# A hybrid decoder layer on eight cores: VectorE works through two channel blocks of the convolution and the recurrence together

## The edit

`dve_conv` and `dve_recur` now take a pair of blocks. The convolution does tap k of both blocks before tap k + 1 of either, then both casts; the recurrence does both multiplications, both scans, both output products. Both blocks of a pair are done in one step of the order: blocks 0 and 1 of either in the step that block 0 had, convolution blocks 2 and 3 in the step that block 3 had, recurrence blocks 2 and 3 in the step that block 2 had. The other step of each pair stays as an empty one.

```diff
-    def dve_conv(n, t):
-        q = 4 * n + t
-        cw = VC["conv_w"] + 4 * t
-        DVE.wait_ge(S["l_xc"], q + 1)
+    def dve_conv(n, t0):
+        pair = (t0, t0 + 1)
         for k in range(3):
-            if k:
-                DVE.wait_ge(S["l_cv"], 3 * q + k)
-            DVE.scalar_tensor_tensor(out=xc[:, t, :], ...).then_inc(S["l_cv"], 1)
-        DVE.wait_ge(S["l_cv"], 3 * (q + 1))
-        if n:
-            DVE.wait_ge(S["mix_mm"], 8 * n)
-        DVE.tensor_copy(xcb[:, t, :], xc[:, t, :]).then_inc(S["l_xcb"], 1)
+            for t in pair:
+                q = 4 * n + t
+                cw = VC["conv_w"] + 4 * t
+                if k:
+                    DVE.wait_ge(S["l_cv"], 6 * (q // 2) + 2 * k - 1 + t % 2)
+                else:
+                    DVE.wait_ge(S["l_xc"], q + 1)
+                DVE.scalar_tensor_tensor(out=xc[:, t, :], ...).then_inc(S["l_cv"], 1)
+        for t in pair:
+            q = 4 * n + t
+            DVE.wait_ge(S["l_cv"], 6 * (q // 2) + 5 + t % 2)
+            if n:
+                DVE.wait_ge(S["mix_mm"], 8 * n)
+            DVE.tensor_copy(xcb[:, t, :], xc[:, t, :]).then_inc(S["l_xcb"], 1)
...
-    def dve_recur(n, t):
...
+    def dve_recur(n, t0):
+        pair = (t0, t0 + 1)
+        for t in pair:
+            q = 4 * n + t
+            DVE.wait_ge(S["l_mu"], q + 1)
+            DVE.wait_ge(S["l_g1"], q + 1)
+            DVE.tensor_tensor(out=ig[t % 2][:], in0=ig[t % 2][:], in1=mu[t % 2][:], op=ALU.mult).then_inc(S["l_g2"], 1)
+        for t in pair:
+            q = 4 * n + t
+            DVE.wait_ge(S["l_g2"], q + 1)
+            if n % 4:
+                DVE.wait_ge(S["l_last"], q - 3)
+            DVE.tensor_tensor_scan(out=mu[t % 2][:], data0=aa[t % 2][:], data1=ig[t % 2][:],
+                                   initial=hlast[:, t:t + 1] if n % 4 else 0.0, ...).then_inc(S["l_h"], 1)
+        for t in pair:
+            q = 4 * n + t
+            DVE.wait_ge(S["l_h"], q + 1)
+            DVE.tensor_tensor(out=l_y32[:, t, :], in0=mu[t % 2][:], in1=GG[:, t, :], op=ALU.mult).then_inc(S["r_y"], 1)
+            DVE.tensor_copy(hlast[:, t:t + 1], mu[t % 2][:, NT - 1:NT]).then_inc(S["l_last"], 1)
...
         dve_conv(n, 0)
         yield
-        dve_conv(n, 1)
         yield
...
+        yield
         dve_conv(n, 2)
-        yield
-        dve_conv(n, 3)
...
         dve_recur(n, 0)
         yield
-        dve_recur(n, 1)
         yield
...
         dve_recur(n, 2)
         yield
-        dve_recur(n, 3)
         yield
```

More of the change, by code:

```diff
@@ L1044, in dve_norm @@
         yield
-    def dve_conv(n, t):
-        q = 4 * n + t
-        cw = VC["conv_w"] + 4 * t
-        DVE.wait_ge(S["l_xc"], q + 1)
+    def dve_conv(n, t0):
+        pair = (t0, t0 + 1)
         for k in range(3):
-            if k:
-                DVE.wait_ge(S["l_cv"], 3 * q + k)
-            DVE.scalar_tensor_tensor(out=xc[:, t, :], in0=XL[:, t, 1 + k:1 + k + NT], scalar=vecs[:, cw + k:cw + k + 1],
-                                     in1=xc[:, t, :], op0=ALU.mult, op1=ALU.add).then_inc(S["l_cv"], 1)
-        DVE.wait_ge(S["l_cv"], 3 * (q + 1))
-        if n:
-            DVE.wait_ge(S["mix_mm"], 8 * n)
-        DVE.tensor_copy(xcb[:, t, :], xc[:, t, :]).then_inc(S["l_xcb"], 1)
+            for t in pair:
[5 more added lines that the diff above has]
+                    DVE.wait_ge(S["l_xc"], q + 1)
+                DVE.scalar_tensor_tensor(out=xc[:, t, :], in0=XL[:, t, 1 + k:1 + k + NT], scalar=vecs[:, cw + k:cw + k + 1],
+                                         in1=xc[:, t, :], op0=ALU.mult, op1=ALU.add).then_inc(S["l_cv"], 1)
+        for t in pair:
[4 more added lines that the diff above has]
+            DVE.tensor_copy(xcb[:, t, :], xc[:, t, :]).then_inc(S["l_xcb"], 1)
     def dve_states(n, j):
@@ L1117, in dve_decay @@
                           op1=ALU.max).then_inc(S["l_m2"], 1)
-    def dve_recur(n, t):
[L1120 to L1132, removed]
+    def dve_recur(n, t0):
[11 more added lines that the diff above has]
+            DVE.tensor_tensor_scan(out=mu[t % 2][:], data0=aa[t % 2][:], data1=ig[t % 2][:],
+                                   initial=hlast[:, t:t + 1] if n % 4 else 0.0, op0=ALU.mult, op1=ALU.add).then_inc(S["l_h"], 1)
+        for t in pair:
[3 more added lines that the diff above has]
+            DVE.tensor_copy(hlast[:, t:t + 1], mu[t % 2][:, NT - 1:NT]).then_inc(S["l_last"], 1)
     def dve_glu(n, m0):
```

## What the kernel has to compute

```python
h = layer_norm(x, ln_in_g, ln_in_b)
z = h @ w_in
u_s5, x_lru, gate_lru = z[..., :512], z[..., 512:1024], z[..., 1024:]
y_s5 = s5_mixer(u_s5, ...)                       # 32 groups of a 64-dim complex diagonal state, GLU
# RG-LRU branch, the one that the change touches:
xc = conv_b + sum(xp[:, k:k + seq] * conv_w[k] for k in range(4))      # causal, depthwise
r  = sigmoid(blockdiag(xc, w_a) + b_a)
ig = sigmoid(blockdiag(xc, w_x) + b_x)
a  = exp(-8 * r * softplus(-lam))
mult = sqrt(1 - a ** 2)
h_t = a_t * h_(t-1) + mult_t * ig_t * xc_t       # linear recurrence along the sequence
y_lru = h_t * gelu(gate_lru)
y = concat(rms_norm(y_s5), rms_norm(y_lru))
h = LN(alpha * h + y @ w_mix_out)
h = LN(alpha * h + CrossAttn(h, LN(mem)))        # 4 heads, 256 memory tokens
h = LN(alpha * h + relu(h @ w_ff1) ** 2 @ w_ff2)
```

## The kernel as it stood

| | before |
|---|---|
| time, median of 3 runs | 1966.34 us (1965.61 to 1966.51) |
| profiled execution, span of the slowest core (core 6) | 1960.6 us |
| spans of the cores | 1950.0 to 1960.6 us |
| mean granted TensorE clock by core | 0.957 to 0.965 |
| TensorE busy | 1733.0 us, 88% of the span |
| VectorE busy | 1421.2 us, 72% |
| ScalarE busy | 1061.5 us, 54% |
| convolution taps, 96 operations | 71.9 us busy, 749 ns each |
| recurrence scans, 24 with a carried state and 8 without | 30.8 and 9.8 us busy, 1284 and 1225 ns each |

### Its profile

One profiled execution on the slowest core, in us unless ns is written; L12 is line 12 of the kernel. 1 busy time (PEld: TensorE's weight loads), 2 busy tenths in 40 slices (PEclk: granted clock), 3 DMA queues, 4 the chain that ended last, 5 costly groups with the idle time before them and its releaser, 6 DMA issues.

```text
span 1960.6 us, 30081 instructions; the slowest of 8 cores (1950.0 to 1960.6 us)
## 1 busy us (share of the span) xinstructions
PE 1733.0 (88%) x9340; PEld 811.5 (41%) x9340; DVE 1421.2 (72%) x2486; ACT 1061.5 (54%) x1730; POOL 159.2 (8%) x293
## 2 busy tenths in 40 slices
PE   3948774699699999999999999999899999999996
PEld 1733232244344444444444454344444443444442
DVE  6786658865778687776887788768886797664444
ACT  6755454654356556556466555654655565344332
POOL 0220011002200011001100110010100010000000
PEclk9869997899899999999999999999999999999998
DMA  8677875578988755466646664565547653634351
GB/s 169 183 204 151 214 247 163 150 227 228 244 202 272 240 203 191 151 210 230 227 172 215 225 220 169 176 231 207 191 132 265 205 200 145 230 117 169 129 193 65
DMA packets 84665, 380.39 MB, mean 194 GB/s; under 512 B 10272, under 2 KB 22816, under 8 KB 50080
## 3 DMA queue, kind: packets, MB, share of 16 engines
q1 hardware_dynamic: 71328, 336.78, 50.0%
q0 software_dynamic: 13184, 41.70, 11.9%
HBM read 330.99 MB, written 70.25 MB: 205 GB/s over the span
## 4 chain that ended last, share of the span: by engine, by line
PE 61%; DVE 18%; issue 8%; DMA 7%; ACT 5%; DVEq 0%; POOL 0%; SPq 0%; ACTq 0%; POOLq 0%
PE bank L509 24%; PE bank L743 11%; PE bank L490 5%; PE bank L491 4%; PE bank L670 3%; PE bank L718 3%; PE bank L373 2%; DVE R L1029 2%; DMA bf_ff2a<-ring 1%; DVE R L1019 1%; PE bank L453 1%; PE bank L558 1%; DVE xc L1053 1%; PE bank L422 1%; DMA sc_a<-ST 1%
## 5 line engine op out<-in xcount | busy, mean ns | idle before, releaser
L509 PE MATMUL bank<-h2b,ring 128*128 128x512 bf16 x1920 | 430.4, 381 | 15.2 <-ACT rl L1686 9.7
L743 PE MATMUL bank<-ffb,ring 128*128 128x512 bf16 x1536 | 339.8, 379 | 3.5 <-DVE R L1321 2.4
L509 PEld LDWEIGHTS bank<-h2b,ring 128*128 128x128 bf16 x1920 | 186.5, 98 | 242.2 <-issue 28.1
L1308 DVE TENSOR_TENSOR ffb<-rl 128x512 bf16<-128x512 f32 x256 | 171.3, 689 | 152.1 <-ACT rl L1686 150.4
L1686 ACT ACTIVATE rl<-bank 128x512 f32<-128x512 f32 x256 | 148.0, 593 | 175.8 <-PE bank L509 134.0
L743 PEld LDWEIGHTS bank<-ffb,ring 128*128 128x128 bf16 x1536 | 149.0, 98 | 182.2 <-issue 5.3
L1630 ACT ACTIVATE bb<-R,avec 128x512 bf16<-128x512 f32 x128 | 85.2, 713 | 128.7 <-DVE R L1246 128.6
L509 PE MATMUL bank<-hb,ring 128*128 128x512 bf16 x640 | 141.5, 379 | 4.5 <-ACT UG L1566 2.4
L1246 DVE SCALAR_TENSOR_TENSOR R<-R,avec,bank 128x512 f32<-128x512 f32 x128 | 92.0, 743 | 46.1 <-PE bank L509 17.0
L1771 POOL DMA_DIRECT2D U<-UG x128 | 69.4, 552 | 663.1 <-ACT UG L1559 661.2
L1649 ACT ACTIVATE P<-bank,s_max 128x256 bf16<-128x256 f32 x128 | 59.2, 472 | 90.1 <-DVE s_max L1257 90.0
(11 more groups left out here) (280 smaller groups left out, 3039.3 us busy)
## 6 DMA issues: line engine op xcount, KB each, us to landing
ring<-bf_ff1a SPq DMA_DIRECT2D x28, 1024.0 KB, 5.1
ring<-bf_ff2a SPq DMA_DIRECT2D x28, 1024.0 KB, 6.4
ring<-bf_ff1b SPq DMA_DIRECT2D x28, 1024.0 KB, 7.0
ring<-bf_ff2b SPq DMA_DIRECT2D x28, 1024.0 KB, 4.9
ring<-sc_c SPq DMA_DIRECT2D x28, 896.0 KB, 6.1
ring<-bf_in SPq DMA_DIRECT2D x21, 1024.0 KB, 8.3
xt<-xT SPq DMA_DIRECT2D x16, 1024.0 KB, 7.6
sc_z<-xt SPq DMA_DIRECT2D x8, 2048.0 KB, 12.1
```

The lines of the kernel that those rows point to most:

```text
L509: ins = PE.matmul(b[:], w[:, m % 4, kt, :], rhs(kt), start=kt == 0, stop=kt == 7)
L743: ins = PE.matmul(b[:], w[:, m % 2, kt, :], ffb[:, kt, :], start=kt == 0, stop=kt == 15)
L1308: DVE.tensor_tensor(out=ffb[:, m, :], in0=rl[m % 2][:], in1=rl[m % 2][:], op=ALU.mult).then_inc(S["ffb"], 1)
```

## Expected

TensorE was taken to set the pace (busy 88% of the span, 61% of the chain of waits), VectorE having slack on average. The sum 6 + 2 - 4 gave a gain of 4 us: 1962.0 us, between 1955 and 1970.

## Measured

The kernel needs nearly the same time, 0.38% more.

| | before | after |
|---|---|---|
| first series, median | 1965.88 us of 7 runs | 1974.31 us of 7 runs |
| ratio, 95% interval | | 1.0038 [1.0027, 1.0050] |
| second series, median | 1968.48 us of 22 runs | 1971.64 us of 10 runs |
| ratio, 95% interval | | 1.0016 [1.0006, 1.0027] |

The kernel became slower, by 0.38% in the first series and 0.16% in the second; both intervals exclude equality.

The account below looks back on a forecast made before the run.

Parts of the forecast that it names:

- What is saved on VectorE: Waits for a predecessor on VectorE: 0.68 us per convolution block, 22 us in 32 blocks; 0.35 us per recurrence block, 11 us.
- How much of the convolution's saving reaches the end: Of the convolution's 22 us saved on VectorE, the chain of waits carries 20/72, so 6 us.
- How much of the recurrence's saving reaches the end: Of the recurrence's 11 us saved, 2 us count, by VectorE's 18% share of the chain of waits.
- The charge for delayed work: Residual updates and feed-forward squares come 2 to 3 us later behind pairs; TensorE waits at a few places, 4 us.
- The way to the other side: Delayed updates and squares hold back banks at most of 32 pairs, TensorE waits 0.25 us each: 1974 us; slower, chance 0.19.

## Afterwards

### Why the prediction was wrong

It forecast a gain of 4 us (1962.0 us, range 1955 to 1970); measured were 1974.31 us, a loss of 0.38%, and 0.16% in a second series. The main cause of the measured outcome: with both recurrence blocks of a pair in the step that the first one had, VectorE's residual updates (R) behind them come about 2 us later. ScalarE squares those updates before it does the activations (sg) that read the two PSUM banks of the GLU, the gate of the S5 branch, and TensorE waits for these banks; the feed-forward sums behind the second pair hold it up in the same way. The recurrence pairs alone measured 1.0028 [1.0017, 1.0038], the same pairs one slot later 1.0007 [0.9991, 1.0024], the convolution pairs alone 0.9979 [0.9963, 0.9994]. After the first 700 us the change adds 5.8 us to TensorE's last start. 3.0 us of it are idle time; the rest goes with more stretches of 3.4 us at half clock, 14 in place of 2 on the eight cores together, whose cause no run isolates.

- *What is saved on VectorE.* The forecast was 0.68 us for each convolution block and 0.35 us for each recurrence block. The trace after has 0.64 and 0.48. This step held. (The recurrence saves more, in part because the forecast took the 0.78 us from a multiplication to its scan in a chunk without a carried state; with one it is 0.85 us.)
- *How much of the convolution's saving reaches the end.* The forecast was 6 us, by the convolution's share of the chain. The convolution pairs alone made the kernel 4.1 us faster. That is net of whatever the delayed residual update between two convolutions costs. The size is about right; that the chain's share is what made it so was not shown.
- *How much of the recurrence's saving reaches the end.* The forecast was 2 us by VectorE's share of the chain. With the pairs one slot later, where they don't hold up those updates, the ratio was 1.0007 [0.9991, 1.0024]: no gain that can be measured. TensorE's idle time after 700 us did fall there, by 2.9 us, but 12 stretches of 3.4 us at half clock in place of 2 cost an estimated 2.1 us a core (from the 1.6 to 1.7 us that one of them cost). With the pairs' blocks in one step but one after the other the ratio was 1.0083, so in that place alternating them was worth 0.55%. One share for all places did not describe either.
- *The charge for delayed work: the step that failed.* "They free PSUM banks and staging buffers, which TensorE reuses after three groups, so mostly it will not wait", 4 us in all for convolution and recurrence together. The recurrence pairs alone cost 0.28%, 5.5 us, after their own saving, and the convolution pairs gained 4.1 us after theirs. The charge looked at the engine that is delayed and at TensorE and left out the engine between. At the GLU in the sixth chunk the delayed update was 1.96 us later. But ScalarE works strictly in its order: squares of R, 1.28 us of table load, then sg. The stage that the GLU belongs to has only two banks, and the second GLU group waited 1.12 us where it had had 0.5 us to spare. TensorE's waits of this kind, for sg and for the feed-forward's R, grew from 6.2 to 10.3 us on the slowest core.
- *What was not priced at all.* The clock. In one place the small new waits (0.62, 0.67 and 0.23 us) were followed, on five of the eight cores, by 3.4 us at half clock; on the slowest core the granted clock was 0.51, 1.2 GHz in place of 2.4, and the 16 matmuls there took 5.28 us in place of 3.62. With the blocks moved up and not alternated, a wait of 2.20 us was followed by eight matmuls in 3.50 us in place of 1.89. The Trainium skill, "TensorE: Matmul & The Clock Gate", the part on what you observe and what is happening, describes these two levels as a clock gate that goes by how busy the array has lately been; the trace agrees in the two levels.
- *The way to the other side.* The prediction named it with 1974 us: delayed updates and squares make TensorE wait. TensorE does wait behind delayed updates, and the first series' median is 1974.31 us; that the time agrees is in part luck, since nearly half of what the change adds goes with the clock, and the second series has 1971.64 us. The chance (0.19) was too small. The prediction spread the waits evenly over all 32 pairs and let them come from banks that the delayed operations free; the traces have them at a handful of places behind the recurrence, at the GLU through ScalarE's queue.

The first 700 us stay open: there the start of the same matmul wandered by 1.3 to 7.4 us between the kernels' profiles without following their times, and no run isolated it. Nor is it settled why the two series of the changed kernel differ (0.38% and 0.16%), or what brings on the stretches at half clock.

### What to carry to other kernels

Alternating two independent chains on one engine saves the dependency waits (here about 0.2 us each), but also turns two short stretches into one long one, and the work that used to slip in between must be looked up by name: who consumes it, and what stands behind that consumer in its own queue. Judge a delay by the slack at the next TensorE group that depends on it through any engine, not by how many buffers the delayed operation itself frees. Try a pair in the slot of its later member first: the same alternation cost 0.28% in the earlier slot and nothing measurable in the later one. And read the granted clock beside the waits: a change of 3 us in idle time can be matched by one of 2 us in the clock.

### What was not expected of the hardware

On VectorE an operation that waits by semaphore for its predecessor started 0.85 us after it, and an independent one of the same kind after 0.65 to 0.69 us: the six alternating taps took 4.11 us (five steps of 0.67 us and one operation of 0.75), two blocks one at a time 2 x 2.46 us for the taps alone. The Trainium skill, "VectorE: DVE Perf Modes", the part on the DRAIN, reports that for eight copies a semaphore after each costs nothing extra over one after the last. Here the operations wait on it as well, and the wait costs about 0.18 us each; the measurement decides for this kernel.

Waits of TensorE of 0.2 to 2.2 us were in places followed by 3.4 us at half clock, which cost about as much again: 1.66 us more for 16 matmuls, and 1.61 us more for eight. Waits of 1.12 and 1.37 us in other places were followed by full clock, and the same three waits (0.62, 0.67 and 0.23 us) by half clock on five cores and by full clock on three. So a wait doesn't decide it alone. In the kernel before, eight cores had 2 such stretches between 720 and 1900 us, in the changed kernel 14, and 23 where the recurrence was moved up without alternating.
